# The norm factors of an output projection and of a dense layer applied after the products

**Trace summary.** One profiled execution on the slowest core, in us unless ns is written; L12 is line 12 of the kernel. 1 busy time (PEld: TensorE's weight loads), 2 busy tenths in 40 slices (PEclk: granted clock), 3 DMA queues, 4 the chain that ended last, 5 costly groups with the idle time before them and its releaser, 6 DMA issues.

```text
span 1326.0 us, 21846 instructions
## 1 busy us (share of the span) xinstructions
PE 1295.8 (98%) x9783; PEld 748.3 (56%) x9783; DVE 339.5 (26%) x670; ACT 322.2 (24%) x702; POOL 0.2 (0%) x4
## 2 busy tenths in 40 slices
PE   7999999999999999999999999999999999999998
PEld 6786999998877744443434444454344444445333
DVE  5666555554676510010010001001011001000100
ACT  5675544444577310010000010001010001000100
POOL 0000000000000000000000000000000000000000
PEclk9999999999999899999999999999999999999999
DMA  9913354356510669999999999999999999999995
GB/s 360 388 57 127 128 190 159 128 197 236 191 64 1 254 255 373 374 359 400 405 409 413 407 409 412 408 409 382 409 409 411 413 405 409 412 408 408 390 407 225
DMA packets 114753, 417.73 MB, mean 315 GB/s; under 512 B 3424, under 2 KB 8160, under 8 KB 102240
## 3 DMA queue, kind: packets, MB, share of 16 engines
q1 hardware_dynamic: 114656, 416.29, 80.6%
HBM read 415.23 MB, written 1.05 MB: 314 GB/s over the span
## 4 chain that ended last, share of the span: by engine, by line
PE 91%; DVE 4%; ACT 3%; DMA 1%; issue 1%; SPq 0%; DVEq 0%; ACTq 0%
PE ps L843 44%; PE ps L858 15%; PE ps L531 7%; PE ps L532 7%; PE ps L533 7%; PE ps L889 2%; PE ps L938 1%; DMA ring<-w_in 1%; PE ps L501 1%; DVE scratch L1425 1%; PE ps L659 1%; ACT scratch L1072 1%; DVE in_lo L1321 1%; PE ps L803 1%; PE ps L787 1%
## 5 line engine op out<-in xcount | busy, mean ns | idle before, releaser
L843 PE MATMUL ps<-ring,xgT 128*64 128x512 f32 (+1 forms) x1536 | 306.0, 550 | 1.3 <-ACT xgT L1208 1.3
L843 PEld LDWEIGHTS ps<-ring,xgT 128*64 128x64 f32 x1536 | 107.5, 137 | 182.9 <-issue 170.9
L1712 DVE TENSOR_TENSOR hT<-ps,hT 128x768 f32<-128x768 f32 (+3 forms) x32 | 24.7, 770 | 576.0 <-PE ps L843 500.3
L843 PE MATMUL ps<-ring,hidT 128*64 128x512 f32 x736 | 167.2, 596 | 0.0
L1533 DVE TENSOR_TENSOR d_lo<-ring,d_hi 128x1024 fp32r<-128x1024 f32 x82 | 100.4, 1225 | 95.4 <-ACT d_hi L1183 95.2
L1224 ACT ACTIVATE hidT<-ps 128x768 f32<-128x768 f32 (+3 forms) x32 | 21.1, 661 | 411.5 <-PE ps L889 206.9
L1183 ACT ACTIVATE d_hi<-ring 128x1024 fp32r<-128x1024 f32 x82 | 87.2, 1063 | 112.9 <-PE ps L533 112.9
L843 PEld LDWEIGHTS ps<-ring,hidT 128*64 128x64 f32 x736 | 50.0, 137 | 94.5 <-issue 93.8
L531 PE MATMUL ps<-hT_hi,d_hi 128*128 128x256 f32 x352 | 99.9, 284 | 0.0
L533 PE MATMUL ps<-hT_hi,d_lo 128*128 128x256 f32 x352 | 99.7, 283 | 0.0
L532 PE MATMUL ps<-hT_lo,d_hi 128*128 128x256 f32 x352 | 99.7, 283 | 0.0
(11 more groups left out here) (260 smaller groups left out, 1398.5 us busy)
## 6 DMA issues: line engine op xcount, KB each, us to landing
ring<-moe_d SPq DMA_DIRECT2D x46, 2048.0 KB, 18.8
ring<-moe_u SPq DMA_DIRECT2D x45, 2048.0 KB, 21.1
ring<-moe_g SPq DMA_DIRECT2D x41, 2048.0 KB, 20.4
more_ring<-moe_g SPq DMA_DIRECT2D x15, 2048.0 KB, 18.4
more_ring<-moe_u SPq DMA_DIRECT2D x11, 2048.0 KB, 18.5
more_ring<-moe_d SPq DMA_DIRECT2D x10, 2048.0 KB, 18.9
ring<-w_in SPq DMA_DIRECT2D x6, 2048.0 KB, 10.1
ring<-dense_g SPq DMA_DIRECT2D x5, 2048.0 KB, 8.0
```

The lines of the kernel that those rows point to most:

```text
L843: ins = pe.matmul(ps[q * HALF:(q + 1) * HALF, b0, 0:wide], x, w[:, i * cols + q * wide:i * cols + (q + 1) * wide], start=first, stop=last, ...
L1712: nc.vector.tensor_tensor(hid[:, 0:w], ps_flat[:, 2 * CH:2 * CH + w], sig[:, 0:w], ALU.mult).then_inc(dve_done, dve_p.step((g, s, "hid", c)))
```

**Timings so far.**

| what | value |
|---|---|
| time of a launch, median of three | 1330.05 us |
| span of the profiled execution | 1326.0 us |
| TensorE (PE) busy | 1295.8 us, 98% |
| VectorE (DVE) busy | 339.5 us, 26% |
| ScalarE (ACT) busy | 322.2 us, 24% |
| DMA, mean of the span | 315 GB/s |
| chain that ended last | PE 91%, DVE 4%, ACT 3%, DMA 1% |

**Reference program.**

```python
for layer in range(DEPTH):
    h = rms_norm(x, attn_norm_g[layer])
    cols = h @ w_in[layer]
    o_a, o_b, o_c = mla(...), sliding_window(...), stick_breaking(...)   # widths 256, 512, 256
    g = out_norm_g[layer]
    mix = concatenate([rms_norm(o_a, g[:256]), rms_norm(o_b, g[256:768]), rms_norm(o_c, g[768:])])
    x = x + mix @ w_out[layer]
    h = rms_norm(x, ffn_norm_g[layer])
    if layer % 2 == 0:
        x = x + (silu(h @ w_gate) * (h @ w_up)) @ w_down     # 1024 x 2816
    else:
        x = x + moe_swiglu(h, ...)                           # the best two of 8 experts, 1024 x 3584
```

**Modification.** The mixers' outputs are transposed and split without their factors, in four groups (A, C, and the two halves of B), three of them ahead of the last value products. The three mixers' partial products go to banks of their own, and the factor of each mixer and row is applied as the partial product is added to the residual. The pieces of the projection come in the order A, C, B, B. The first half of the residual is transposed after the sixth of the eight pieces, the second after the first dense piece (layer 0) or between the router's products (layer 1). The dense layer works on the unscaled residual: a product of ones and a diagonal spreads the row factor over all partitions (`r_row`), which scales the gate ahead of a Silu; the up part stays unscaled, and its factor is applied as the dense result is added. The last two dense pieces run by column halves, each added when it is done, and three pieces of the next layer's input projection are split ahead of its transposes. Buffers are laid out anew for this, and from piece 42 on the pieces' slots are turned by two.

```diff
+OUT_ORDER = (0, 3, 1, 2)
+MIXER_OF = ("A", "B", "B", "C")
+MIX_STAT = {"A": 12, "B": 13, "C": 14}
+MIX_T = {"A": (0, 4), "C": (6, 5), "B0": (2, 3), "B1": (4, 2)}
+PB_BANK = (6, 7, 0, 1, 1, 6, 7, 0)
+OUT_BANKS = {(0, "A"): (6, 7), (0, "C"): (0, 1), (0, "B"): (4, 5), (1, "A"): (2, 3), (1, "C"): (6, 7), (1, "B"): (0, 1)}
...
+TURN = 42
+
+
+def half_slot(q):
+
+    return q % SPLIT if q < TURN else (q + 2) % SPLIT
+
+
+def slot_user_before(q):
+
+    return q - (SPLIT if not TURN <= q < TURN + SPLIT else 2 if q < TURN + 2 else 6)
...
             with ExitStack() as projection:
-                in_hT_lo, in_hi, in_lo = (projection.enter_context(nc.sbuf_tensor(n, shape, F32R)) for n, shape in (
-                    ("in_hT_lo", [P, KD, T]), ("in_hi", [P, IN_SPLIT, PIECE]), ("in_lo", [P, IN_SPLIT, PIECE])))
+                in_hT_lo, in_lo, in_hi = (projection.enter_context(nc.sbuf_tensor(n, shape, F32R)) for n, shape in (
+                    ("in_hT_lo", [P, KD, T]), ("in_lo", [P, IN_SPLIT, PIECE]), ("in_hi", [P, IN_SPLIT, PIECE])))
...
             stick = sb_stage("stick", [P, HC, SEG])
+            sb_stage("beside", [P, 2304])
+            cols = sb_stage("cols", [P, TT, IN_COLS])
+            scratch = sb_stage("scratch", [P, 8 * SEG])
+            mla_v = sb_stage("mla_v", [P, TT, HA * HD])
         with ExitStack() as stage:
             def sb_stage(name, shape, dt=F32):
                 return stage.enter_context(nc.sbuf_tensor(name, shape, dt))
-            d_hi = sb_stage("d_hi", [P, SPLIT, PIECE], F32R)
-            d_lo = sb_stage("d_lo", [P, SPLIT, PIECE], F32R)
+            hid_hi = sb_stage("hid_hi", [P, 2, 4 * T], F32R)
+            hid_lo = sb_stage("hid_lo", [P, 2, 4 * T], F32R)
+            d_hi_01 = sb_stage("d_hi_01", [P, 2, PIECE], F32R)
+            d_lo_01 = sb_stage("d_lo_01", [P, 2, PIECE], F32R)
             hT_hi = sb_stage("hT_hi", [P, KD, T], F32R)
             hT_lo = sb_stage("hT_lo", [P, KD, T], F32R)
-            hid_hi = sb_stage("hid_hi", [P, 2, 4 * T], F32R)
-            hid_lo = sb_stage("hid_lo", [P, 2, 4 * T], F32R)
+            d_hi_23 = sb_stage("d_hi_23", [P, 2, PIECE], F32R)
+            d_lo_23 = sb_stage("d_lo_23", [P, 2, PIECE], F32R)
         with ExitStack() as stage:
             def sb_stage(name, shape, dt=F32):
                 return stage.enter_context(nc.sbuf_tensor(name, shape, dt))
...
-        junk = stick[:, :, :].rearrange("p h s -> p (h s)")
+        mix_hi, mix_lo = (t[:, :, :].rearrange("p c (k t) -> p (c k) t", t=T) for t in (hid_hi, hid_lo))
...
+        junk = hT_flat[:, 1536:2048]
...
-        sig_d, gated_d = hT_flat[:, 0:1024], hT_flat[:, 1024:2048]
-        hidden_d = xn[:, 0, :]
+        silu_d = hT_flat[:, 0:1024]
+        r_diag = hT_flat[:, 1024:1280].rearrange("p (a n) -> p a n", a=TT)
+        r_row = hT_flat[:, 1280:1536]
+        hidden_d, gate_d = xn[:, 0, :], xn[:, 1, :]
+        up_ps, gate_ps = ps_flat[:, 0:2 * CH], ps_flat[:, 2 * CH:4 * CH]
...
-            def transposes(l, what):
-
...
-                source = xres if scaled_later(l, what) else xn
-                if not scaled_later(l, what):
-                    stay_warm(0, 4)
...
-                        pe.wait_ge(act_done if a else dve_done, at((what, l, a)))
-                elif what == "attn_n" and l:
-                    stay_warm(0, 1)
-                for k in range(KD):
...
+            def mixer_transposes(l, g):
+
+                pe.wait_ge(dve_done, at({"A": ("oA_read", l), "C": ("oC_read", l), "B0": ("oB_read", l, 0),
+                                         "B1": ("oB_read", l, 1)}[g]))
+                k0, bank = MIX_T[g]
+                for k in (k0, k0 + 1):
                     for a in range(TT):
-                        ins = pe.transpose(ps[:, b0 + k // 2, (k % 2) * T + a * P:(k % 2) * T + (a + 1) * P],
-                                           source[:, a, k * P:(k + 1) * P], ident)
+                        ins = pe.transpose(ps[:, bank, (k % 2) * T + a * P:(k % 2) * T + (a + 1) * P],
+                                           mixed[:, a, k * P:(k + 1) * P], ident)
+                ins.then_inc(pe_done, pe_p.step(("mix_T", l, g)))
...
+            def sum_transposes(l, n):
+
+                pe.wait_ge(dve_done, at(("proj", l, n, "B", TT - 1)))
+                for k in range(4 * n, 4 * n + 4):
+                    for a in range(TT):
+                        ins = pe.transpose(ps[:, 4 + k // 2, (k % 2) * T + a * P:(k % 2) * T + (a + 1) * P],
+                                           xres[:, a, k * P:(k + 1) * P], ident)
                     if k % 2 == 1:
-                        ins.then_inc(pe_done, pe_p.step((what + "_T", l, k // 2)))
+                        ins.then_inc(pe_done, pe_p.step(("ffn_n_T", l, k // 2)))
...
+                    if h == 7:
+                        mixer_transposes(l, "A")
+                        mixer_transposes(l, "C")
+                        mixer_transposes(l, "B0")
...
-
-                pe.wait_ge(dve_done, at(("oB_read", l, 1)))
-                transposes(l, "mix_n")
                 for q in range(N_OUT):
                     (_, n), r = L_PIECES[l][q]
+                    mixer = MIXER_OF[r]
                     if n == 0:
-                        pe.wait_ge(dve_done, at(("mix_n_done", l, r)))
+                        pe.wait_ge(dve_done, at(("mix_done", l, ("A", "B0", "B1", "C")[r])))
+                    elif r == 0:
+                        pe.wait_ge(dve_done, at(("mix_done", l, "B1")))
+                    elif r == 3:
+                        pe.wait_ge(dve_done, at(("proj", l, 0, "A", TT - 1)))
+                    elif r == 1:
+                        pe.wait_ge(dve_done, at(("proj", l, 0, "C", TT - 1)))
                     pe.wait_ge(dve_done, at(("rest", l, q)))
...
+                            ins = three_passes(ps[:, OUT_BANKS[n, mixer][a], :], mix_hi[:, k, tokens],
+                                               mix_lo[:, k, tokens], hi_of(q)[:, part], lo_of(q)[:, part],
+                                               k % 2 == 0 and r != 2, k % 2 == 1 and r != 1)
                     ins.then_inc(pe_done, pe_p.step(("piece", l, q)))
-                transposes(l, "ffn_n")
+                    if q == 0:
+                        mixer_transposes(l, "B1")
+                    if q == 5:
+                        sum_transposes(l, 0)
...
+                    if q == N_OUT:
+                        sum_transposes(l, 1)
+                    if q == N_OUT + 2:
+                        pe.wait_ge(dve_done, at(("r_diag", l)))
+                        for a in range(TT):
+                            ins = pe.matmul(ps[:, 4, a * P:(a + 1) * P], C("ones"), r_diag[:, a, :], start=a == 0,
+                                            stop=True, skip_group_check=True)
+                        ins.then_inc(pe_done, pe_p.step(("r_sum", l)))
+
+                pe.wait_ge(dve_done, at(("hid_lo", l, len(FF_CHUNKS) - 1)))
+                pe.wait_ge(dve_done, at(("rest", l, last)))
+                for n in range(2):
+                    for q in (last - 1, last):
+                        for a in range(TT):
+                            ins = down(q, n, a, False, q == last)
+                    ins.then_inc(pe_done, pe_p.step(("ffn_half", l, n)))
...
+                pe.wait_ge(dve_done, at(("proj", l, 1, "A", TT - 1)))
+                for k in range(KD):
+                    if k == 4:
+                        sum_transposes(l, 1)
                     if k % 2 == 0:
-                        pe.wait_ge(act_done if k < 4 else dve_done, at(("ffn_n_done", l, k // 2)))
...
-                act.wait_ge(dve_done, at(((what, l), "r")))
-                nc.scalar.activation(xn[:, 1, :], xres[:, 1, :], ACT.Copy,
-                                     scale=stat[:, 5:6]).then_inc(act_done, act_p.step((what, l, 1)))
...
+            def sum_hi(l, b):
+                act.wait_ge(pe_done, at(("ffn_n_T", l, b)))
+                for k in (2 * b, 2 * b + 1):
+                    nc.scalar.activation(hT_hi[:, k, :], ps[:, 4 + b, (k % 2) * T:(k % 2 + 1) * T], ACT.Copy,
+                                         scale=G("ffn_g", l)[:, k:k + 1]).then_inc(act_done, act_p.step(("ffn_n_hi", l, b)))
+
+            def mixer_hi(l, g):
+                k0, bank = MIX_T[g]
+                act.wait_ge(pe_done, at(("mix_T", l, g)))
+                for k in (k0, k0 + 1):
+                    nc.scalar.activation(mix_hi[:, k, :], ps[:, bank, (k % 2) * T:(k % 2 + 1) * T], ACT.Copy,
+                                         scale=G("out_g", l)[:, k:k + 1]).then_inc(act_done, act_p.step(("mix_hi", l, g)))
...
+                    elif l:
+                        act.wait_ge(pe_done, at(("piece", l - 1, len(L_PIECES[l - 1]) - 3)))
...
+                if l:
+                    in_lead(l, range(IN_SPLIT))
+                for b in range(4):
+                    if l == 0:
+                        in_lead(l, [b])
+                    row_hi(l, b)
```

(222 more changed lines are left out.)

129 lines of the change are left out of this document (52 added, 77 removed).

**Outcome.** New time over old: 0.9843, so faster.

The changed kernel takes 1308.06 us (median of four runs, 1307.5 to 1310.41) against 1330.54 us of the kernel before on the same chip: a ratio of 0.9843, 95% interval 0.9829 to 0.9856. The medians lie 22.5 us apart; the ratio stands for 20.9 us, its interval for 19.2 to 22.8. The profiled execution took 1305.5 us instead of 1326.0, which is 20.5 us less.

What follows compares the result with a forecast made beforehand. TensorE was taken to set the pace. Savings of about 12 (layer 0), 1.8 (between layers), about 6 (layer 1's projection) and half a microsecond (router) made 20 us, giving 1310 us, 8 in 10 between 1304 and 1318.

Steps and rivals of the forecast that it cites:

- Layer 0: Attention's last value products to the dense layer: squares, root and scaling leave TensorE's way at two stops; about 12 us saved.
- What the dense layer pays: Layer 0's dense layer: starts at once, but pays 3 us for the second half's transposes and the row-factor sum.
- Between the layers: Last dense product to first input product, 4.5 us before: adding one half while the other is multiplied saves about 1.8.
- Layer 1's projection: Layer 1's output projection, same as layer 0's, its pieces ending at 448.31 before: about 6 us saved.
- The router: Layer 1, around the router: half a microsecond saved, as it still waits for the second half of the sum.
- a plain shift of the experts: Expert stretch: experts and their loads start about 20 us earlier, since slots are freed by the same work.
- the experts are paced by TensorE and not by their loads: Expert stretch: TensorE paces despite DMA share 0.99; rival, loads pace and stalls add: about 1334 us; chance of slower 0.02.
- The feared stalls on VectorE and ScalarE: Both engines split pieces, take squares and add within the same 20 us; new stalls may eat some of the gain.

**Why the prediction was right.**

The main cause is that TensorE no longer waits while root mean squares are taken. The new arithmetic, order of sums and layout were all kept, and the waits for the factors were put back ahead of both output projections and of the dense layer (with four filler products in each, the transposes that belong there, and the split of one weight piece moved behind the roots). The kernel then took 1334.81 us; without those waits it takes 1308.06, and the kernel before took about 1330. With the waits ahead of the projections alone it took 1325.58 us, 17.5 more than the changed kernel; with the one ahead of the dense layer alone 1314.67 us, 6.6 more. These two prices hold in the new order, where ScalarE starts the squares at 105.40 us and not at 96.86, so they come to more than the change gained. TensorE's clock is not the main cause: its mean granted clock was 0.994 of full speed in the profiled execution before and 0.995 after, and a thousandth of 1326 us is 1.3 us of the 20.5.

The prediction of 1310 us (measured: 1308.06) took 20 us off the time before, a sum of four terms. They are judged by TensorE's lead over the kernel before in the two traces.

- Layer 0, where squares, root and scaling leave TensorE's way twice, was forecast at about 12 us. The lead is 15.0 us at the first dense product and 13.7 at the end of the dense layer. The forecast start of the projection pieces (100.5) and their end (123.9) came out at 100.04 and 123.57. What the dense layer pays for the second half's transposes and the sum that spreads the row factor was put too high, at 3 us: the products resume 0.79 us after the transposes begin (126.45 to 127.24) and the sum holds them up by some 0.8 us (132.96 to 133.88, less the usual 0.12 from product to product), 0.17 us of it waiting; together about 1.6 us. VectorE had the diagonal with the row factor at 133.35, just as the third dense piece ended. The lead falls by 1.3 us only, since the kernel before lost some 0.5 us here too: its first six dense products took 1.19 us instead of 0.71, at a granted clock of 0.70 (137 to 141 us).
- Between the layers, where one half is added while the other is still multiplied, 1.8 us were forecast and 1.9 measured: from the end of the dense layer to the first input product 2.5 us pass instead of 4.5. This was read from the traces and not run by itself.
- Layer 1's projection was forecast at 6 us and measured at 5.7 (the lead grows from 15.6 to 21.3 us).
- The router was forecast to gain half a microsecond. Up to the first expert product 0.7 us are gained. Then 1.5 us are lost, which the prediction had not seen: it expected a plain shift of the experts, but the first sixteen expert products take 5.15 us against 3.65 before, at a granted clock of 0.66 in those 4 us. Why the clock was lower there stays open.

So the waits were named rightly, one by one. That the sum of 20 us came so near the 20.5 us between the two profiled executions is in part luck: layer 0 gave 1.7 us more than forecast, and the experts took 1.5 of them back. The 22.5 us between the medians are no better measure of the terms, since executions of the kernel before scatter from 1327.64 to 1332.1 us.

That the experts are paced by TensorE and not by their loads was read from the chain of waits, and it decided whether the 22 us would reach the end at all. A run in which two of the first loads went out 25 and 11 us later measured 1308.09 us, so the loads have room to spare at this point; and further on the load queue waits for expert products to free slots while TensorE waits for no load, in spite of a DMA share of 0.99.

The feared stalls on VectorE and ScalarE, which now split pieces, take squares and add within the same 20 us, came to almost nothing: through the projection TensorE waits only before the transposes of the first half (0.05 of 4 us idle between 115 and 119 us of the trace). VectorE is busy for 3.96 of the 4 us there, so it has little left to give in that place; between 107 and 111 us, while the squares are taken, it is busy for 1.10.

**What to carry to other kernels.**

A row factor that commutes with a product belongs behind it, in an add that has to be made anyway: the squares and the root are then taken while TensorE multiplies, as long as the partial sums' banks are not needed again, and the price is one more partial sum per factor. Here VectorE first used the factors 10.5 us after the first piece had started, and TensorE hardly waited (0.05 us in the stretch that was tightest). What the move is worth is read from TensorE's timeline, from the end of the last product before the norm to the first one after it, less what the new transposes and sums take; here that sum gave 20 us, and 20.5 lay between the traces. Filler products in such a wait count as busy, so a busy share of 98% does not rule it out. Whether a shift ahead of a long stretch reaches the end depends on what paces that stretch, and a run that only delays its loads, read together with what the load queue waits for, tests that.

**What the runs showed of the hardware.**

Part of the gain is lost again in TensorE's clock, at the first expert products. Rows of the stretch in the changed kernel, below them those of the run in which the dense layer waits, and last those of the kernel before (engines' busy us, granted clock, DMA share, GB/s):

```profile
439.00:443.00 4.00, 3.46 (x8) 2.48 (x8) 2.71 (x7) 0.00 (x0) 0.00 (x0) 0.57 0.02 6
443.00:447.00 4.00, 1.62 (x11) 1.18 (x12) 1.50 (x7) 2.17 (x5) 0.00 (x0) 0.91 0.00 0
447.00:451.00 4.00, 4.00 (x14) 1.26 (x12) 2.99 (x25) 0.00 (x0) 0.00 (x0) 0.66 0.00 0
451.00:455.00 4.00, 4.00 (x64) 1.98 (x64) 0.00 (x0) 0.00 (x0) 0.00 (x0) 1.00 0.13 25
```

```profile
449.00:453.00 4.00, 4.00 (x9) 2.51 (x10) 3.16 (x10) 0.00 (x0) 0.00 (x0) 0.56 0.15 59
453.00:457.00 4.00, 1.74 (x11) 1.04 (x9) 1.11 (x5) 2.17 (x5) 0.00 (x0) 1.00 0.00 0
457.00:461.00 4.00, 3.88 (x24) 1.47 (x28) 3.38 (x28) 0.00 (x0) 0.00 (x0) 1.00 0.00 0
```

```profile
460.00:464.00 4.00, 4.00 (x11) 2.73 (x12) 3.75 (x10) 0.00 (x0) 0.00 (x0) 0.54 0.07 27
464.00:468.00 4.00, 2.26 (x14) 1.45 (x12) 0.59 (x3) 2.05 (x5) 0.00 (x0) 1.00 0.00 0
468.00:472.00 4.00, 3.36 (x16) 1.26 (x16) 3.53 (x28) 0.11 (x1) 0.00 (x0) 1.00 0.01 2
```

In all three, the router's small products and the gather run partly at the lower of the two levels, 1.2 GHz (a granted clock of 0.57, 0.56 and 0.54), and TensorE is idle for much of the 4 us ahead of the experts (busy for 1.62, 1.74 and 2.26 us). In the changed kernel the first expert products are then at the lower level again for part of their time (0.66; sixteen take 5.15 us); in the other two they are at the full 2.4 GHz (3.65 us). The run in which the dense layer waits has the same instructions just ahead of them as the changed kernel. In the runs with the projections waiting, with both waits and with late loads they took 5.21, 5.28 and 6.00 us. The Trainium skill, in "TensorE: Matmul & The Clock Gate", section "Part 1: The HAM clock gate (the "warmup" mystery)", says of the start of a kernel that how many products run at the lower level varies from run to run of one kernel. No trace here can show that for these products, as each kernel has one trace; whether the 1.5 us belong to the changed kernel or to its execution stays open. No run was made for it.
